# Post- and pre-norm factors of the last stage from a logarithm and an exponential on ScalarE, with activation tables loaded by hand

## The diff under test

`variance`, `diagonals`, `spread` and GpSimd's power are gone for the three norms of the last stage. In their place ScalarE reads the sums in PSUM, takes Ln(sum/D + EPS) and then Exp(-0.5 times that), for all 272 tokens on all partitions, into SBUF, from where VectorE reads the factors. The activation table sets are loaded by hand: one with both functions at the start of the program, one with Silu ahead of the gate loop, and the first again after it. On ScalarE the first norm's two passes stand ahead of the weight split `w_high(6)`, and the second's behind `w_high(GATE0 + NH)`.

```diff
+LOG_EXP = "natural_log_exp_and_others"
+SILU = "silu_and_others"
...
+                nc.scalar.preload_act_table_set(LOG_EXP)
                 w_high(0)
                 act.wait_ge(l_g, 16)
...
-                for x in range(3):
-                    pool.wait_ge(s_var, x + 1)
-                    if x:
-                        pool.wait_ge(s_dg, x)
-                    nc.gpsimd.tensor_tensor(rms, var, power.to_broadcast([P, 3]), ALU.pow).then_inc(s_rms, 1)
+                nc.gpsimd.memset(eps, EPS).then_inc(s_c, 1)
...
                 totals(0)
-                spread(0)
+
...
                     for k in range(KD):
                         last = gate_up(j, k)
-                        if j == 2 and k == KD // 2:
-                            spread(1)
                     last.then_inc(s_pgu, 1)
...
                 totals(2)
-                spread(2)
...
+                def root(x):
+
+                    act.wait_ge(s_sum, x + 1)
+                    if x == 0:
+                        act.wait_ge(s_c, 3)
+                    if x == 2:
+                        act.wait_ge(s_sc, KD)
+                    nc.scalar.activation(factors[x], psum[:, 0:T], ACT.Ln, scale=1.0 / D, bias=eps).then_inc(s_root, 1)
+                    act.wait_ge(s_root, x + 1)
+                    nc.scalar.activation(factors[x], factors[x], ACT.Exp, scale=-0.5).then_inc(s_row, 1)
+
...
+                root(0)
                 w_high(6)
...
                 w_high(GATE0 + NH)
-                act.wait_ge(s_row, 2)
-                nc.scalar.activation(row, prow[:, 0:T], ACT.Copy).then_inc(s_keep, 1)
+                root(1)
+                nc.scalar.preload_act_table_set(SILU)
                 for j in range(NJ):
...
+                nc.scalar.preload_act_table_set(LOG_EXP)
                 for q in range(DOWN0 + 1, DOWN0 + NH):
                     w_high(q)
...
+                root(2)
...
-                variance(0)
-                diagonals(0)
-
                 dve.wait_ge(s_row, 1)
...
-                    nc.vector.tensor_tensor(y[:, k, :], y[:, k, :], prow[:, 0:T], ALU.mult).then_inc(s_sc, 1)
+                    nc.vector.tensor_tensor(y[:, k, :], y[:, k, :], once, ALU.mult).then_inc(s_sc, 1)
...
-                variance(1)
-                diagonals(1)
                 w_low(GATE0 + NH)
-                dve.wait_ge(s_keep, 1)
+                dve.wait_ge(s_row, 2)
                 read_gate_up(0)
...
-                variance(2)
-                diagonals(2)
-
                 dve.wait_ge(s_row, 3)
```

More of the change, by code:

```diff
@@ L1702, in tail @@
         acc = room[:, KD * T:(KD + 1) * T]
-        diag = kept.more[:, 6 * P + 2 * T:9 * P + 2 * T].rearrange("p (x c) -> p x c", x=3)
+        once = kept.more[:, 6 * P + 2 * T:6 * P + 3 * T]
         hh = m.sb("hh", [P, KD, T], F32R)
@@ L1711, in tail @@
         row = room[:, (KD + 1) * T:(KD + 2) * T]
-        var = kept.more[:, P:P + 3]
-        rms = kept.more[:, P + 4:P + 7]
+        factors = [once, row, once]
+        eps = kept.more[:, P + 1:P + 2]
         g_mix = kept.g_mix
@@ L1720, in tail @@
         psum = m.ps("psum", [P, 512])
-        prow = m.ps("prow", [P, 512])
         turned = [[pg[2 * x + g].rearrange("p (k c) -> p k c", k=4) for g in range(2)] for x in range(len(ROWS))]
@@ L1725, in tail @@
         s_wh, s_wl, s_ss = kept.first_high, kept.first_low, kept.squares
-        (l_x, l_g, s_c, s_sv, s_sr, s_od, s_to, s_oh, s_ol, s_pm, s_y, s_sq, s_acc, s_sum, s_var, s_rms, s_dg,
-         s_row, s_keep, s_sc, s_x1, s_hh, s_hl, s_pgu, s_gm, s_gu, s_sg, s_a, s_ah, s_al, s_pd, s_out, s_store) = (
+        (l_x, l_g, s_c, s_sv, s_sr, s_od, s_to, s_oh, s_ol, s_pm, s_y, s_sq, s_acc, s_sum, s_root,
+         s_row, s_sc, s_x1, s_hh, s_hl, s_pgu, s_gm, s_gu, s_sg, s_a, s_ah, s_al, s_pd, s_out, s_store) = (
              m.sem(n) for n in (
                  "x", "gains", "consts", "o_var", "o_rms", "o_scaled", "o_turned", "o_high",
-                 "o_low", "mixed", "evicted", "squares", "accumulated", "summed", "var", "rms", "diagonal", "rms_row", "row_kept", "scaled",
+                 "o_low", "mixed", "evicted", "squares", "accumulated", "summed", "root", "rms_row", "scaled",
                  "resid", "h_high", "h_low", "gate_up", "gate_scaled", "gate_up_read", "silu", "act", "a_high",
@@ L1795, in _ @@
                 nc.gpsimd.memset(ones, 1.0).then_inc(s_c, 1)
-                nc.gpsimd.memset(var, 1.0).then_inc(s_c, 1)
-                for x in range(3):
-                    pool.wait_ge(s_var, x + 1)
-                    if x:
-                        pool.wait_ge(s_dg, x)
-                    nc.gpsimd.tensor_tensor(rms, var, power.to_broadcast([P, 3]), ALU.pow).then_inc(s_rms, 1)
+                nc.gpsimd.memset(eps, EPS).then_inc(s_c, 1)
             @block.tensor
@@ L1816, in totals @@
                     pe.wait_ge(s_acc, KD * (x + 1))
-                    after(pe, s_var, x)
+                    after(pe, s_root, x)
                     nc.tensor.matmul(psum[:, 0:T], ones, acc, start=True, stop=True, skip_group_check=True).then_inc(s_sum, 1)
[L1820 to L1830, removed]
                 for x in range(len(ROWS)):
@@ L2005, in accumulate @@
                         nc.vector.tensor_tensor(acc, acc, sq[:, x % 2, :], ALU.add).then_inc(s_acc, 1)
[L2007 to L2025, removed]
                 def h_low(k):
@@ L2091, in _ @@
                     w_low(DOWN0 + c + NH)
-                variance(2)
-                diagonals(2)
                 dve.wait_ge(s_row, 3)
                 dve.wait_ge(s_y, 2 * KD)
-                factors = prow[:, None, 0:T].to_broadcast([P, PAIR, T])
+                twice = once[:, None, :].to_broadcast([P, PAIR, T])
                 for x in range(KD // PAIR):
                     part = slice(PAIR * x, PAIR * (x + 1))
-                    nc.vector.tensor_tensor(y[:, part, :], y[:, part, :], factors, ALU.mult).then_inc(s_sc, 1)
+                    nc.vector.tensor_tensor(y[:, part, :], y[:, part, :], twice, ALU.mult).then_inc(s_sc, 1)
                     dve.wait_ge(s_sc, KD + x + 1)
```

## The program it belongs to

```python
def rmsnorm(x, g):
    xf = x.astype(jnp.float32)
    y = xf * lax.rsqrt(jnp.mean(xf * xf, axis=-1, keepdims=True) + EPS)
    return (y * g.astype(jnp.float32)).astype(x.dtype)

def trunk_layer(...):
    ...
    mix = jnp.concatenate([oa, ob], axis=-1) @ w_out
    x = x + rmsnorm(mix, norm_mix_post)
    hf = rmsnorm(x, norm_ffn_pre)
    ff = (jax.nn.silu(hf @ w_gate) * (hf @ w_up)) @ w_down
    x = x + rmsnorm(ff, norm_ffn_post)
    return x, (ka, va, logf, kb, vb)
```

## Where the time went without the edit

| what | value |
|---|---|
| time, median of 3 runs | 741.4 us |
| profiled execution, its own time | 745.91 us |
| its span (slowest core, 3) | 744.2 us |
| TensorE busy | 680.7 us, 91% |
| VectorE busy | 379.2 us, 51% |
| ScalarE busy | 311.9 us, 42% |
| granted TensorE clock, 505 to 512 us | 0.94 |
| granted TensorE clock, 512 to 520 us | 0.69 |
| granted TensorE clock, 520 to 525.5 us | 0.52 |
| granted TensorE clock, 525.5 to 535 us | 0.94 |
| starts of gate matmuls, one after the other, at 520.79, 521.01 and 521.24 us | about 0.226 us apart |
| the same at 547.09, 547.21 and 547.34 us | about 0.125 us apart |
| ScalarE's pass over 128x272, PSUM to SBUF (L1920) | 0.40 us |
| ScalarE's pass over 128x272, SBUF to SBUF (L1947) | 0.43 us |
| spreading matmuls of the second norm, at 539.24 us | 0.93 us, 6 matmuls |
| first down group read out by ScalarE (L1920) | at 670.90 us |
| activation table loads in the trace | 4 (L526, L595, L1412, L1947) |

### One profiled run, no edit

How to read it: one execution, slowest core, us unless ns; L and a number is a source line. 1 busy time by engine, 2 the same in 40 slices (tenths; PEclk the granted TensorE clock), 3 DMA queues, 4 the chain that set the end, 5 groups by cost and what they waited for, 6 DMA issues and landing times. The chain is left out here.

```text
span 744.2 us, 14189 instructions; the slowest of 8 cores (729.0 to 744.2 us)
## 1 busy us (share of the span) xinstructions
PE 680.7 (91%) x5897; PEld 630.3 (85%) x5897; DVE 379.2 (51%) x772; ACT 311.9 (42%) x532; POOL 25.7 (3%) x50
## 2 busy tenths in 40 slices
PE   4999999999999998967799889696999999999993
PEld 4999898999999997746588766596999999999993
DVE  4591442522116227164788576675766565555423
ACT  5553225111124210234687666684354444443410
POOL 1100000000000000010002000100000000000000
PEclk9999999999999999987899999797898999988997
DMA  8711433411316322669298774473155455637201
GB/s 259 252 72 50 149 69 103 137 72 58 101 43 213 120 72 61 207 172 284 92 223 162 198 238 141 144 243 134 58 172 203 165 175 170 209 127 242 69 2 60
DMA packets 48280, 106.42 MB, mean 143 GB/s; under 512 B 9680, under 2 KB 27872, under 8 KB 41792
## 3 DMA queue, kind: packets, MB, share of 16 engines
q1 hardware_dynamic: 48216, 105.51, 45.5%
HBM read 90.95 MB, written 14.54 MB: 142 GB/s over the span
## 5 line engine op out<-in xcount | busy, mean ns | idle before, releaser
L76 PE MATMUL frt_pp<-frt_xh,kept_split 128*128 128x264 f32 (+3 forms) x352 | 109.7, 312 | 11.2 <-DVE frt_xl L651 10.8
L78 PE MATMUL frt_pp<-frt_xh,frt_wk_lo 128*128 128x264 f32 (+3 forms) x352 | 108.7, 309 | 0.0
L1850 PE MATMUL tail_pg<-tail_hh,tail_wh 128*128 128x272 f32 x352 | 106.2, 302 | 2.3 <-DVE tail_hl L2029 2.3
L77 PE MATMUL frt_pp<-frt_xl,kept_split 128*128 128x264 f32 (+3 forms) x352 | 108.1, 307 | 0.0
L1851 PE MATMUL tail_pg<-tail_hl,tail_wh 128*128 128x272 f32 x352 | 105.6, 300 | 0.0
L1852 PE MATMUL tail_pg<-tail_hh,tail_wl 128*128 128x272 f32 x352 | 105.5, 300 | 0.0
L76 PE MATMUL frt_pp<-frt_wv_hi,frt_xh 128*128 128x260 f32 (+3 forms) x328 | 99.7, 304 | 1.9 <-DVE frt_wv_lo L657 1.9
L77 PE MATMUL frt_pp<-frt_wv_lo,frt_xh 128*128 128x260 f32 (+3 forms) x328 | 98.9, 302 | 0.0
L78 PE MATMUL frt_pp<-frt_wv_hi,frt_xl 128*128 128x260 f32 (+3 forms) x328 | 98.8, 301 | 0.0
L76 PEld LDWEIGHTS frt_pp<-frt_xh,kept_split 128*128 128x128 f32 x352 | 67.9, 193 | 14.3 <-issue 10.8
L1850 PEld LDWEIGHTS tail_pg<-tail_hh,tail_wh 128*128 128x128 f32 x352 | 71.7, 204 | 2.5 <-issue 2.4
(11 more groups left out here) (229 smaller groups left out, 1292.3 us busy)
## 6 DMA issues: line engine op xcount, KB each, us to landing
kept_rows<-in_w_gu SPq DMA_DIRECT2D x15, 1024.0 KB, 5.8
kept_raw<-in_w_slab SPq DMA_DIRECT2D x24, 512.0 KB, 5.1
kept_rows<-mid_neg_c SPq DMA_DIRECT2D x8, 1024.0 KB, 11.3
kept_rows<-in_x_ctx SPq DMA_DIRECT2D x7, 1024.0 KB, 9.3
kept_raw<-in_w_gu SPq DMA_DIRECT2D x7, 1024.0 KB, 5.8
kept_rows<-in_w_dn SPq DMA_DIRECT2D x5, 1408.0 KB, 8.7
kept_raw<-in_w_dn SPq DMA_DIRECT2D x3, 1408.0 KB, 7.7
out_va<-kept_more SPq DMA_DIRECT2D x16, 256.0 KB, 2.1
```

The costliest lines, as they stand in the source:

```text
L76: nc.tensor.matmul(out, a_hi(k), b_hi(k), start=(k == 0), stop=False, skip_group_check=True)
L77: nc.tensor.matmul(out, a_hi(k), b_lo(k), start=False, stop=False, skip_group_check=True)
L78: last = nc.tensor.matmul(out, a_lo(k), b_hi(k), start=False, stop=(k == kk - 1), skip_group_check=True)
L1850: nc.tensor.matmul(out, h_w[:, a, k, :], hh[:, k, :], start=(k == 0), stop=False, skip_group_check=True)
```

## Measured

The kernel now needs 0.62% less time.

The changed kernel takes 737.86 us (median of 8 runs, 734.83 to 769.87), and the kernel before, on the same occasions, 741.61 us (median of 8, 740.09 to 746.05). The ratio is 0.9938 with a 95% interval of 0.991 to 0.9967, which is 4.6 us less with an interval of 2.4 to 6.7 us (each share times 741.61). The two medians, which are over all runs, lie 3.75 us apart. The mean span of the eight cores fell from 735.2 us (13 runs of the kernel before) to 731.0 us (7 runs of the changed one), by 4.2 us.

The account below looks back on a forecast made before the run. TensorE was taken to bound the last stage, idle at the mixer's post-norm and the very end. Terms 2.35 + 3.0 + 0.8 - 0.6 = 5.55 us take 741.4 to 735.9 us, range 733.7 to 738.3.

Parts of the forecast that it names:

- first norm: Ahead of the gate matmuls: factors 3.0 us earlier, some given back to the weight split; 2.35 us saved.
- second norm: Middle norm, ahead of the gate: TensorE does not wait for its factors; six spreading matmuls go, some 0.8 us saved.
- third norm: Last norm, at the very end: a 4.02 us chain with nothing beside it becomes 1.0 us, 3.0 us saved.
- table reload ahead of the down projection: After the last Silu: a 1.28 us load delays the second down slab to about 671.3, idling TensorE 0.6 us.
- The clock: At the first norm: TensorE still idles about 4 us, so the granted clock falls again as before (0.52).
- the feared drop after the reload's hole: Second down group: clock drops, 66 matmuls at 0.226 us rather than 0.125, 6.7 us more, ending 742.6; slower chance 0.02.
- The two loads that went from the earlier stages: Table loads dropped before the last stage: counted as nothing, since TensorE is busy there.

## Afterwards

### Why the prediction was right in its causes, and which terms were mis-sized

The time went down by 4.6 us (ratio 0.9938, interval 0.991 to 0.9967; medians over all runs 737.86 against 741.61 us), where 5.55 us less and 735.9 us had been forecast. The main cause is that in two places where TensorE or the end of the program waits for a norm's factors, a chain of four steps over three engines, 3.3 to 4.02 us from the sums to the first scaling, became two ScalarE passes of 0.49 and 0.43 us, 0.98 to 0.99 us in all. (The kernel before is said to have five such steps; the trace shows four for these two norms.) Behind the three passes of VectorE that ended at 514.02, the first norm's old chain on the slowest core was:

```profile
514.11 0.85 POOL L1801 TENSOR_TENSOR kept_more<-kept_more 128x3 f32<-128x3 f32 x1 [32.38 <-DVE kept_more L2015]
514.99 0.61 DVE L2024 TENSOR_SCALAR kept_more<-kept_eye,kept_more 128x128 f32<-128x128 f32 x3 [0.96 <-POOL kept_more L1801]
515.66 1.75 PE L1828 MATMUL tail_prow<-kept_more 128*128 128x128 f32 x6 [2.26 <-DVE kept_more L2024]
```

The hops between its steps are 0.03 to 0.09 us each; the steps themselves, 0.59, 0.85, 0.61 and 1.75 us, are the rest.

The last stage of the kernel takes 218.5 to 218.8 us on every core, against 223.2 to 223.9 on the four cores compared before. Means over 12 cores with the old norms (four of the kernel before and the eight of it with only the loads by hand) and the eight cores after give the first three terms, in us; the reload's is the change of the down projection from 66.02 to 67.03:

| term | forecast | measured |
|---|---|---|
| first norm: gate matmuls start earlier | -2.35 | -2.04 (1.7 to 2.5 by core) |
| second norm: its spreading matmuls gone | -0.8 | -0.88 |
| third norm: shorter end | -3.0 | -2.76 (2.1 to 3.1 by core) |
| table reload ahead of the down projection | +0.6 | +1.01 |
| sum | -5.55 | -4.67 |

The three terms that missed by more than 0.1 us all missed to the side of too much gain. The interval of the time is far wider than the gap between 4.67 and 4.6, so the terms rest on the traces and not on that agreement.

- **The first norm** was forecast to save 3.0 us of chain and give 0.65 back to a weight split that now stands behind the exponential. That is what the trace has: the split of 1.89 us ends near 523.26, the first piece of the gate projection's input starts on ScalarE at 523.17, and VectorE waits 0.47 us for it. With the first norm alone put back the old way, the stage grew by 1.6 to 2.4 us.
- **The third norm** is the largest term. With it alone put back, the end grew from 9.7 us to between 12.0 and 12.8.
- **What was mis-sized in both**: the old chain was read from one core, where its six spreading matmuls took 1.75 us. On cores like that the terms come out at 2.5 and 3.0 us, near the forecast. On other cores the matmuls took 1.03 to 1.29 us, with the same wait ahead of them: in the changed kernel with the third norm the old way, the granted clock was 1.00 on a core that took 1.03 us, and 0.50 on another that took 1.75 us. The price of 4.02 us was the upper end of the chain and not its mean.
- **The second norm** was forecast off the waiting path, with only its six matmuls to gain, 0.8 us. Gate and up matmuls took 135.9 us in the two kernels where these stood between them, and 135.0 to 135.2 in the four without. No kernel had the second norm alone put back.
- **The reload after the last Silu** was the forecast's warning, with the right place and mechanism and too small a size, and its working does not give its number. It set the end of the low half of the second slab of down weights (669.96, and 1.28 us for the load) against the readout of the first group of down matmuls at 670.90, which makes 0.34 us and not the 0.6 that went into the sum. The readout is the wrong mark, since TensorE goes on with the second group before it: on that core at 670.64, 0.68 us after the slab, and against this the load does make 0.60. Four small things make the rest of the 1.01. The slack is 0.57 us on cores 4 to 7 of the same trace. The load held ScalarE up by more than its own 1.28 us: the next activation started 1.74 us after the last one's start (661.44 to 663.18 in the trace of the changed kernel), against 0.34 us with the load moved (658.93 to 659.27), so by 1.40. The slab was then ready at 668.87 and TensorE, which had its last matmul at 667.90 and starts one every 0.125 us, went on at 668.92, 0.05 us behind the slab and 0.9 us late. And its next matmul followed after 0.23 us (669.15). With the load moved behind two weight splits, TensorE's wait vanished and the stage was 1.06 us shorter on the mean of the cores. The Trainium skill, in "ScalarE: Activation LUTs", section *What ACT_TABLE_LOAD costs*, counts 1283 ns for the load and about 2.66 us for a switch with its drain; the trace agrees on the first and measures 1.40 us for the whole delay here.
- **The clock** was expected to fall in the hole of the first norm as before, and it did: 0.50 from 524.3 to 528.4 us, against 0.52 before. The hole did not shrink enough to spare that, and the feared drop after the reload's hole did not come: the matmuls behind it start 0.13 us apart (669.15, 669.28, 669.41).
- **The two loads that went from the earlier stages** were counted as nothing, since TensorE was said to be busy there. With the three loads by hand and the old norms the kernel took 742.97 us, ratio 1.001 (0.9982 to 1.0037), and its cores' mean span was 0.9 us longer, about the reload's hole. The forecast's number stands within that noise, but its reason was too broad. In the trace before, the load of 1.28 us ahead of the attention's first exponential, at 331.59, is on the path of a matmul that waits 2.07 us for that exponential. On the 40 cores of the five kernels without that load the matmul waits 0.6 us on average, against 1.8 on cores 4 to 7 before, and the exponential starts 8.8 us after the first score matmul and not 10.1. From that matmul to the end of the attention it then takes 136 to 148 us by core, so a gain of 1.3 us cannot be followed any further.

### What to carry to other kernels

A chain of small steps over several engines, in a place where nothing else runs, costs the whole duration of every step, however few elements it has (here 0.85 us for a power over three columns, and 0.22 us for all the hops together): look for the form in which one engine does it in two passes, where the data already lie on all partitions. A hand-placed table load is a weight in an engine's queue, and its price is set by what stands behind it: put it behind the work that another engine is waiting for, and size the slack at the moment that the waiting engine becomes free and not at the readout that comes after. Where the cores of one run start a stage up to 13 us apart, measure the stage on every core, since one time of the slowest core does not show 2 us.

### What was not expected of the hardware

- The same six small matmuls, after the same wait of about 2.26 us, took 1.03, 1.15, 1.29 or 1.76 us on four cores at the first norm of the kernel before with only the loads by hand, at a mean granted clock of 1.00, 0.84, 0.71 and 0.50 over them. The new chain has no matmul behind the wait, and the end of the program, from the last sum matmul on, varies by 0.2 us over all cores (9.7 to 9.9) instead of 0.8 (12.0 to 12.8).
- The logarithm took 0.49 us and the exponential 0.43 us over the same 272 columns. The logarithm has its bias in a column of SBUF and reads PSUM, the exponential has constants and reads SBUF. The Trainium skill, in "ScalarE: Activation LUTs", section *What ACT_TABLE_LOAD costs*, gives an activation with a column as bias about 93 ns more; by it the two would be some 0.51 and 0.41 us, an estimate from the Trainium skill, and the trace lies close, with 0.06 us between them.
